# Six unused gaps in SBUF ahead of the split operands of a two-network fp32 kernel

## The diff under test

A helper `gap` allocates a tensor that nothing reads or writes. Six of them stand ahead of the split operands; no instruction is added, taken away or moved.

```diff
+        def gap(name, columns, stack=ctx):
+
+            sb("gap_" + name, [P, columns // 4], F32, stack)
+
...
         x = sb("x", [P, KD, S])
+        gap("x", 480)
         xh = sb("xh", [P, KD, S], F32R)
         xl = sb("xl", [P, KD, S], F32R)
...
         raw = sb("raw", [P, RAW_SLOTS, PANEL])
+        gap("w", 384)
         wl = sb("wl", [P, SLOTS, PANEL], F32R)
         wh = sb("wh", [P, SLOTS, PANEL], F32R)
...
         ffn = ExitStack()
+        gap("u", 64, ffn)
         uh = sb("uh", [P, KF, S], F32R, ffn)
         ul = sb("ul", [P, KF, S], F32R, ffn)
...
         mix = ExitStack()
+        gap("y", 192, mix)
         yrh = sb("yrh", [P, RH, S], F32R, mix)
...
         merge_mem = ExitStack()
+        gap("m", 288, merge_mem)
         mh = sb("mh", [P, KD, S], F32R, merge_mem)
...
+        gap("yg", 192, out_mem)
         ygh = sb("ygh", [P, KD, S], F32R, out_mem)
```

## The program it belongs to

```python
def first_block(...):
    for l in range(DEPTH):
        x = x + 0.5 * swiglu(rmsnorm(x, norm_ffn1[l]), w_ffn1_in[l], w_ffn1_out[l])
        h = rmsnorm(x, norm_mix[l])
        x = x + mixing_sublayer(h, w_in[l], b_forget[l], ret_norm[l], w_o_ret[l], w_o_fox[l], w_out[l])
        x = x + 0.5 * swiglu(rmsnorm(x, norm_ffn2[l]), w_ffn2_in[l], w_ffn2_out[l])
    return rmsnorm(x, norm_final)
...
def hybrid_layer(x, pos, g_pre, w_in, sinks, ...):
    h = rmsnorm_2(x, g_pre) @ w_in
    (a_q, a_k, a_v, b_b, b_c, b_x, c_q, c_kv, c_kr, d_q, d_k, d_v, gate) = jnp.split(h, SPLIT_IDX, axis=-1)
    ...
    y = rmsnorm_2(y, g_grp.reshape(N_GROUPS, GROUP_WIDTH)).reshape(b, s, D_MIX)
    y = y * jax.nn.silu(gate)
    return x + rmsnorm_2(y @ w_out, g_post)
```

## The kernel as it stood

| | |
|---|---|
| time, median of 3 | 3046.18 us |
| profiled execution, time / span | 3046.38 us / 3044.6 us |
| mean granted TensorE clock | 0.986 of full |
| TensorE busy | 2962.6 us, 97% |
| VectorE / ScalarE busy | 1446.5 us, 48% / 998.0 us, 33% |
| chain that ended last | PE 93%, DVE 3%, ACT 2%, issue 1%, DMA 0% |
| matmuls in all | 13442 |
| moving `xh`/`xl` with stationary `wh`/`wl` (L464 to L466) | 3 x 2384 |
| moving `uh`/`ul` | 3 x 704 |
| moving `wh`/`wl`, stationary `xh`/`xl` (L566 to L568) | 3 x 192 |
| moving `ygh`/`ygl` | 3 x 128 |

### One profiled run, no edit

One profiled execution on the slowest core, in us unless ns is written; L12 is line 12 of the kernel. 1 busy time (PEld: TensorE's weight loads), 2 busy tenths in 40 slices (PEclk: granted clock), 3 DMA queues, 4 the chain that ended last, 5 costly groups with the idle time before them and its releaser, 6 DMA issues.

```text
span 3044.6 us, 36861 instructions
## 1 busy us (share of the span) xinstructions
PE 2962.6 (97%) x13442; PEld 2381.3 (78%) x13442; DVE 1446.5 (48%) x2087; ACT 998.0 (33%) x1546; POOL 0.2 (0%) x4
## 2 busy tenths in 40 slices
PE   7999999999999999999999999999998999999996
PEld 6888887778888887888887778888887877777775
DVE  6443345555544425444255555544425445554545
ACT  4222223333322312222123233332223335434453
POOL 0000000000000000000000000000000000000000
PEclk9999999999999999999999999999999999999988
DMA  3323232112233332223232212323232211122111
GB/s 132 96 90 104 90 111 81 62 56 83 90 97 96 96 98 84 96 91 102 90 115 84 73 45 76 97 91 96 91 103 79 73 56 49 50 76 69 49 35 56
DMA packets 69368, 251.67 MB, mean 83 GB/s; under 512 B 7696, under 2 KB 7824, under 8 KB 69008
## 3 DMA queue, kind: packets, MB, share of 16 engines
q1 hardware_dynamic: 68400, 246.46, 25.6%
q10 hardware_dynamic: 864, 3.79, 0.3%
HBM read 248.13 MB, written 2.10 MB: 82 GB/s over the span
## 4 chain that ended last, share of the span: by engine, by line
PE 93%; DVE 3%; ACT 2%; issue 1%; DMA 0%; SPq 0%; DVEq 0%; ACTq 0%
PE bank L464 26%; PE bank L465 26%; PE bank L466 26%; PE bank L566 1%; PE bank L568 1%; PE bank L567 1%; PE bank L621 1%; PE bank L631 1%; PE bank L811 1%; PE bank L797 1%; PE bank L822 1%; PE bank L688 1%; PE bank L741 1%; PE bank L768 1%; PE bank L753 1%
## 5 line engine op out<-in xcount | busy, mean ns | idle before, releaser
L464 PE MATMUL bank<-xh,wh 128*128 128x512 f32 x2384 | 956.4, 401 | 21.8 <-DVE start_d L2065 9.6
L465 PE MATMUL bank<-xl,wh 128*128 128x512 f32 x2384 | 944.3, 396 | 0.0
L466 PE MATMUL bank<-xh,wl 128*128 128x512 f32 x2384 | 944.2, 396 | 0.0
L1454 DVE TENSOR_TENSOR wl<-raw,wh 128x1024 fp32r<-128x1024 f32 x460 | 560.5, 1219 | 294.0 <-ACT wh L1061 293.1
L1061 ACT ACTIVATE wh<-raw 128x1024 fp32r<-128x1024 f32 x460 | 482.9, 1051 | 411.0 <-PE bank L466 255.6
L464 PEld LDWEIGHTS bank<-xh,wh 128*128 128x128 f32 x2384 | 449.8, 189 | 136.2 <-issue 19.3
L466 PEld LDWEIGHTS bank<-xh,wl 128*128 128x128 f32 x2384 | 449.2, 188 | 109.2
L465 PEld LDWEIGHTS bank<-xl,wh 128*128 128x128 f32 x2384 | 449.9, 189 | 106.4 <-issue 1.9
L466 PE MATMUL bank<-uh,wl 128*128 (+1 forms) x704 | 276.3, 393 | 0.0
L465 PE MATMUL bank<-ul,wh 128*128 (+1 forms) x704 | 276.3, 392 | 0.0
L464 PE MATMUL bank<-uh,wh 128*128 (+1 forms) x704 | 273.9, 389 | 0.0
(11 more groups left out here) (355 smaller groups left out, 2843.9 us busy)
## 6 DMA issues: line engine op xcount, KB each, us to landing
raw<-stream SPq DMA_DIRECT2D x460, 512.0 KB, 3.5
x<-x_t SPq DMA_DIRECT2D x4, 512.0 KB, 7.5
dec<-decay ACTq DMA_DIRECT2D x2, 1024.0 KB, 6.2
out<-x SPq DMA_DIRECT2D x8, 256.0 KB, 2.0
rp<-rope ACTq DMA_DIRECT2D x2, 512.0 KB, 6.9
cst<-const SPq DMA_DIRECT2D x1, 708.5 KB, 10.0
ffraw<-ff_w ACTq DMA_DIRECT2D x2, 316.0 KB, 9.7
posi<-pos SPq DMA_DIRECT2D x1, 256.0 KB, 10.1
```

Source lines behind the costliest of these rows:

```text
L464: pe.matmul(o, wh[:, s, c], rhs_h, start=first, stop=False)
L465: pe.matmul(o, wh[:, s, c], rhs_l, start=False, stop=False)
L466: return pe.matmul(o, wl[:, s, c], rhs_h, start=False, stop=last)
L1454: dve.tensor_tensor(wl[:, at.slot, :], raw[:, at.raw, :], wh[:, at.slot, :].bitcast(F32), ALU.subtract).then_inc(split_lo, 1)
```

## Expected

TensorE was taken to bound the kernel nearly everywhere (97% busy, 93% of the chain of waits). The terms summed as 3046 - 31 + 3 = 3018 us, 8 times in 10 between 3002 and 3049 us.

## Measured

Run time stayed within half a per cent, down by 0.28%.

The kernel with the six gaps took 3035.41 us (median of 7, 3031.66 to 3039.84); the kernel before took 3046.18 us beside it (median of 7, 3043.85 to 3047.72). The ratio is 0.9972, with a 95% interval of 0.9962 to 0.9981: 10.8 us or 0.28% less, where 28 us were forecast. The profiled execution took 3033.97 us, its span was 3032.2 us, and its mean granted TensorE clock 0.984 where that of the kernel before was 0.986.

The account below looks back on a forecast made before the run.

Parts of the forecast that it names:

- That two speeds existed and were a matter of address: Merge and token-major matmuls: steps of about 233 ns at distance 192 modulo 256, 228 to 229 ns at 64.
- The term of `xh`: Matmuls with `xh` moving: distance 192 to 64 takes about 4.3 ns off each of 7152, 31 us less.
- The term of the token-major products: Token-major products: distance goes to 192, each of 576 matmuls loses 4.5 ns, 2.6 us back.
- operands at untried distances were left as they were: `uh` and `ygh` to 128, `yrh` to 0, `mh` to 32: no change; 9 us if all `uh` matmuls became slow.
- the chance of 0.62: Whole kernel: chance given to a time faster by over 0.2%.
- The case named for the other side: `xh` stays slow from another cause, `uh` becomes slow: 3046 + 9 = 3055 us; slower by over 0.2% had 0.13.

## Afterwards

### Why the prediction was right in its mechanism and wrong in its sum

**The main cause.** TensorE is 97% busy, and no instruction changed. The gaps changed the distance between the two operands of a matmul in SBUF (start of the moving one minus start of the stationary one, modulo 256 bytes), and that distance sets the step, the nanoseconds between the starts of neighbouring 128x512 matmuls. Measured means at full clock, from the kernel before, the one after and those with other gaps:

| distance | step | seen with |
|---|---|---|
| 0 | 226.7 to 227.3 ns | `uh`, `ygh`, `yfh`, `xh`, token-major weights (`yrh`: 230.2 ns, see the last section) |
| 64 | 228.9 to 229.4 ns | `xh`, `uh`, `mh`, `yrh`, `yfh`, token-major weights (`yrh` in one kernel: 230.1 ns) |
| 32, 96, 128, 160, 192, 224 | 232.4 to 234.2 ns | `mh` at 32 and 224, the latent queries `cqh` of the hybrid layers at 96, `uh` and `ygh` at 128, `yrh` and `yfh` at 160, `xh`, `ygh` and token-major weights at 192 |

The change brought `xh` from 192 to 64 (29.4 us less over 7152 matmuls) and took `uh` from 64 to 128 (7.3 us more over 2112), the token-major weights from 64 to 192 (2.2 us more) and `mh` from 64 to 32 (1.7 us more). That it is the distance was shown from three sides. With everything shifted by 480 bytes and no distance changed, the time stayed (ratio 1.0008, 0.9997 to 1.002). With only the weights shifted by 384 bytes, `xh` became fast without having moved; at equal granted clock TensorE's busy time fell by 27.5 us, where the steps add up to 27.9 us, and the span by 25.5 us. With the weights shifted by 192 bytes, which brings `xh` to distance 0, the kernel took 3002.2 us, ratio 0.9863 (0.9846 to 0.9879).

**That two speeds existed and were a matter of address: right.** The forecast saw in the trace of before that matmuls with `xh` and `ygh` moving started 233.3 ns apart and those with `yrh`, `yfh` and the token-major weights 228 to 229 ns apart, at one shape and one clock, and sorted them by the distance modulo 256. A gap of 128 bytes and one of 384 ahead of the weights gave the same time within 0.5 us (3027.6 and 3027.1 us), as a period of 256 bytes wants.

**The term of `xh`, 31 us less for going from 192 to 64: right.** 29.4 us were measured; the step fell by 4.1 ns, not 4.3.

**The term of the token-major products: near.** 2.6 us more were forecast, as 576 times 4.5 ns, and 2.2 us measured. The trace of the kernel before shows 5.0 ns between the two speeds (228.3 and 233.3), and for 128x512 alone; measured were 4.2 ns there and 3.1 ns for the 192 matmuls that are 128x384.

**The step that failed: operands at untried distances were left as they were.** The forecast wrote that `uh` goes to a distance that no row shows, put it at no change, and named 9 us as the price if it became slow. It did: 228.90 to 232.38 ns, 7.3 us. With only a gap of 64 bytes ahead of `uh`, which moves it to 128, the kernel took 3057.8 us where the one before took 3044.2 us (ratio 1.0047, 1.0029 to 1.0066). `mh`, treated in the same way, cost 1.7 us, and `yrh` to `ygl` gave back 0.4 us, so the operands left as they were cost 8.6 us, half of the 17 us by which the forecast was too low. With two distances known, one slow and one fast, a third had an even chance of either, so half of the 9 us belonged in the sum. The trace of the kernel before held more than that, a third distance: `cqh` stands at 96, and its matmuls are slow.

```profile
2410.37 0.40 PE L464 MATMUL bank<-cqh,wh 128*128 128x512 f32 x1
...
2415.29 0.39 PE L464 MATMUL bank<-cqh,wh 128*128 128x512 f32 x1
```

That is 4.92 us / 21 = 234.3 ns. Later runs showed that only 0 and 64 of the eight multiples of 32 are fast, so an operand moved blindly off 64 loses more often than not.

**What was missing: the granted clock.** The forecast has no term for it. The steps say 18.5 us less, the spans 12.4 us and the medians 10.8 us. Of the 6 us between steps and spans, about 5 us is clock and 0.9 us is idle time of TensorE. The executions of the kernel after were granted 0.982 to 0.985, the profiled one of before 0.986. What that is worth can be read from the kernel before alone: an execution at 0.990 took 3035.85 us and one at 0.985 took 3048.43 us on one chip, 2.5 us for each 0.001. So 0.002 less makes 5 us. In the trace of the kernel before, the 600 us of the hybrid layers from 2400 us on, in which TensorE was busy for 574.22 us, were granted 0.96, and the 400 us from 700 us on, in which it was busy throughout, 1.00. The Trainium skill, on the page "TensorE: Matmul & The Clock Gate" in the section "What's actually happening", says that the array is throttled by default and that activity releases the throttle; the trace agrees as far as it goes. Why the change should have lowered the granted clock stays open. It isn't simply that a faster `xh` costs clock: the kernel with `xh` fastest of all was granted 0.986 to 0.987, while the one with only `uh` slowed had 0.984 to 0.986.

**The range and the other side.** The time lay in the range, but 3018 us was 17 us too low. The kernel became faster, as forecast, but by 0.28% (0.19 to 0.38%), only just more than the 0.2% from which the chance of 0.62 counted. The case named for the other side, in which `xh` stays slow and `uh` joins it, came true by half: `uh` did join.

### What to carry to other kernels

When TensorE is busy throughout, compare the distance between matmul starts across stretches of one shape and one clock, not the mean lengths; a difference of 2% there, between operands that only their address tells apart, was worth 25 us (distance 64) to 40 us (distance 0) of a span of 3045 us here. Before moving buffers, list start of moving minus start of stationary for each pair: here 0 modulo 256 bytes was best, 64 next, and one gap of 192 bytes ahead of the weights gave 1.4%, where the six gaps gave 0.3%. A pair whose distance has not been measured goes into the forecast with a price and a chance, not as unchanged.

### What was not expected of the hardware

The Trainium skill, on the page "SBUF — State Buffer" in the section "Who interferes with whom", gives TensorE two independent read ports, one for the moving operand and one for the weight load, and says that it never waits on anyone. The steps here depend on where the two operands begin relative to each other, by up to 7 ns in 227, with the other engines' work unchanged, so in this kernel the two reads are not free of each other in effect; the measurement decides. That they meet in some part of SBUF is argued from this, not shown, as no run took the weight load away.

The Trainium skill, on the page "TensorE: Matmul & The Clock Gate" in the section "Wait — 56ns, not 53.3ns?", states 215.7 ns from start to start for 512 columns at full clock. The lowest mean that any of these split matmuls reached was 226.7 ns; what the other 11 ns are was not tested.

In these traces the distance matters only at 2.4 GHz. Where 1.2 GHz was granted, neighbouring matmuls with `xh` moving start 426 to 427 ns apart in all the traces, whether `xh` is at 192, 64 or 0. The first two rows are of the kernel before (`xh` at 192), the last two of the one with 192 bytes ahead of the weights (`xh` at 0):

```profile
25.33 0.63 PE L464 MATMUL bank<-xh,wh 128*128 128x512 f32 x1
...
29.17 0.63 PE L464 MATMUL bank<-xh,wh 128*128 128x512 f32 x1
```

```profile
25.38 0.63 PE L469 MATMUL bank<-xh,wh 128*128 128x512 f32 x1
...
29.22 0.63 PE L469 MATMUL bank<-xh,wh 128*128 128x512 f32 x1
```

Both are 3.84 us / 9 = 426.7 ns.

One mean doesn't fit the table. After the full change `yrh` stood at distance 0 and took 230.2 ns, while `yfh` beside it, at the same distance, took 227.2 ns. The trace shows that it is what came just before, not the operand. In 12 of its 16 stretches `yrh` follows matmuls with `xh`, which are at distance 64; in 2 it follows `yfh`, which is at 0 itself. From the trace of the kernel after, first a stretch behind `yfh`, then one behind `xh`, each up to the next `yfh`:

```profile
686.47 0.39 PE L474 MATMUL bank<-yrh,wh 128*128 128x512 f32 x1
...
689.19 0.39 PE L474 MATMUL bank<-yfh,wh 128*128 128x512 f32 x1
...
697.42 0.40 PE L474 MATMUL bank<-yrh,wh 128*128 128x512 f32 x1
...
700.19 0.39 PE L474 MATMUL bank<-yfh,wh 128*128 128x512 f32 x1
```

The 12 steps take 2.72 us (226.7 ns each) behind `yfh` and 2.77 us (230.8 ns) behind `xh`, where the first ten lie between 224 and 236 ns and the next ones at 226 to 227 ns. With 192 bytes ahead of the weights, which puts `xh` at 0 and `yrh` at 64, the first four steps after the same switch are 236, 235, 232 and 232 ns in the mean and `yrh` takes 230.1 ns. So a switch between 0 and 64 costs up to ten slow steps in these traces; why is not known.

Nor is a slow distance a fixed cost for each matmul. At the slow distances the single steps are spread over some 228 to 238 ns (at 96 and 128 up to 241 ns) and at 64 mostly over 225 to 232 ns, while at distance 0 nearly all are 226 or 227 ns.
